# A transformer step on one core: four operand slots for one weight stream, whole-block low parts and bf16 lookups in the top-k search

**Trace summary.** How to read it: one execution, slowest core, us unless ns; L and a number is a source line. 1 busy time by engine, 2 the same in 40 slices (tenths; PEclk the granted TensorE clock), 3 DMA queues, 4 the chain that set the end, 5 groups by cost and what they waited for, 6 DMA issues and landing times.

```text
span 2356.3 us, 57212 instructions
## 1 busy us (share of the span) xinstructions
PE 2220.5 (94%) x18892; PEld 2105.3 (89%) x18892; DVE 1809.5 (77%) x4178; ACT 1197.0 (51%) x2404; POOL 250.2 (11%) x250
## 2 busy tenths in 40 slices
PE   5999899999999999999899888998989999999998
PEld 4888799898999999999798667998889999999997
DVE  3536569997998678887746655599989995788876
ACT  3324445455555555555456443455555554555554
POOL 2001003330000002210000110011200000022200
PEclk8989899999999999999899568999999999999999
DMA  9746469997566779986443224488876656789973
GB/s 334 252 175 229 164 202 361 347 367 262 170 190 178 249 237 318 321 290 226 147 144 117 64 92 142 131 268 271 294 234 190 188 171 218 243 302 321 312 230 135
DMA packets 200510, 535.36 MB, mean 227 GB/s; under 512 B 22337, under 2 KB 88065, under 8 KB 199265
## 3 DMA queue, kind: packets, MB, share of 16 engines
q1 hardware_dynamic: 165888, 401.81, 51.5%
q0 software_dynamic: 34528, 132.37, 16.7%
HBM read 489.88 MB, written 44.21 MB: 227 GB/s over the span
## 4 chain that ended last, share of the span: by engine, by line
PE 75%; DVE 20%; DMA 2%; ACT 2%; issue 1%; SPq 0%; DVEq 0%; ACTq 0%
PE ps L1558 22%; PE ps L1559 21%; PE ps L1560 21%; DVE spl L868 5%; PE ps L1940 4%; DVE big L1264 2%; DMA big<-in_ada_w 1%; DVE big L1360 1%; DVE big L1365 1%; DVE big L1363 1%; PE ps L1620 1%; PE ps L1842 1%; PE ps L1826 1%; PE ps L1604 1%; PE ps L1893 1%
## 5 line engine op out<-in xcount | busy, mean ns | idle before, releaser
L1558 PE MATMUL ps<-hs,spl 128*128 128x256 f32 (+1 forms) x4960 | 1445.2, 291 | 83.0 <-DVE hs L923 32.9
L1559 PE MATMUL ps<-hs,spl 128*128 128x256 f32 (+1 forms) x4960 | 1425.0, 287 | 0.0
L1560 PE MATMUL ps<-hs,spl 128*128 128x256 f32 (+1 forms) x4960 | 1420.8, 286 | 0.0
L544 ACT ACTIVATE spl<-raw 128x512 fp32r<-128x512 f32 x1240 | 777.4, 630 | 719.2 <-PE ps L1560 714.8
L868 DVE TENSOR_TENSOR spl<-raw,spl 128x512 fp32r<-128x512 f32 x1240 | 824.4, 687 | 372.6 <-ACT spl L544 360.7
L1558 PEld LDWEIGHTS ps<-hs,spl 128*128 128x128 f32 x4960 | 952.2, 192 | 129.0 <-issue 65.4
L1559 PEld LDWEIGHTS ps<-hs,spl 128*128 128x128 f32 x4960 | 951.5, 192 | 0.2
L1560 PEld LDWEIGHTS ps<-hs,spl 128*128 128x128 f32 x4960 | 947.7, 191 | 0.0
L661 ACT ACTIVATE acts<-ps 128x256 f32<-128x256 f32 x256 | 98.2, 384 | 171.5 <-PE ps L1560 170.2
L1426 DVE TENSOR_TENSOR oh<-rstd,choice 128x512 bf16<-128x512 bf16 x384 | 139.3, 417 | 0.0
L454 POOL DMA_INDIRECT big<-in_peer_v,row_of x48 | 67.5, 1407 | 581.4 <-DVE big L1491 313.5
(11 more groups left out here) (270 smaller groups left out, 1380.7 us busy)
## 6 DMA issues: line engine op xcount, KB each, us to landing
raw<-in_peer_u SPq DMA_DIRECT2D x256, 512.0 KB, 4.3
raw<-in_peer_v SPq DMA_DIRECT2D x256, 512.0 KB, 4.1
act_spill<-acts SPq DMA_DIRECT2D x256, 128.0 KB, 4.2
acts<-act_spill SPq DMA_DIRECT2D x256, 128.0 KB, 3.9
oh<-in_ada_w POOLq DMA_DIRECT2D x48, 512.0 KB, 6.4
big<-in_ada_w POOLq DMA_DIRECT2D x8, 2048.0 KB, 10.1
raw<-in_peer_wq SPq DMA_DIRECT2D x32, 512.0 KB, 3.5
raw<-in_hg_w_in SPq DMA_DIRECT2D x32, 512.0 KB, 3.5
```

The costliest lines, as they stand in the source:

```text
L544: act.activation(spl[:, slot % 2, 0, cols], raw[:, slot, cols], ACT.Copy).then_inc(high_ready, 1)
L1558: pe.matmul(out, spl[:, slot, 0, cols], high, start=start, stop=False, skip_group_check=True)
L1559: pe.matmul(out, spl[:, slot, 0, cols], low, start=False, stop=False, skip_group_check=True)
L1560: return pe.matmul(out, spl[:, slot, 1, cols], high, start=False, stop=stop, skip_group_check=True)
```

**Old kernel.**

- time, median of 3: 2364.46 us (2358.09 to 2364.71)
- the profiled execution's own time: 2358.09 us
- its span: 2356.3 us
- PE busy: 2220.5 us (94%)
- DVE busy: 1809.5 us (77%)
- ACT busy: 1197.0 us (51%)
- mean granted TensorE clock: 0.956
- chain that ended last: PE 75%, DVE 20%, DMA 2%, ACT 2%

**Task.**

```python
def _peer(h, wq, keys, u, v):          # 8 heads, 128 keys on each side
    q = (hb @ wq).reshape(T, PEER_HEADS, 2, PEER_DK // 2)
    s = jnp.einsum('thpc,hpkc->thpk', q, keys)
    v1, i1 = lax.top_k(s[:, :, 0], 16)
    v2, i2 = lax.top_k(s[:, :, 1], 16)
    comb = (v1[..., :, None] + v2[..., None, :]).reshape(T, PEER_HEADS, 256)
    vals, sel = lax.top_k(comb, 16)
    e1 = jnp.take_along_axis(i1, sel // 16, axis=-1)
    e2 = jnp.take_along_axis(i2, sel % 16, axis=-1)
    eid = e1 * N_KEYS + e2
    gate = jax.nn.softmax(vals, axis=-1)
    act = gelu(jnp.einsum('thkd,td->thk', u[eid], hb))
    return jnp.einsum('thk,thkd->td', gate * act, v[eid])
```

**Change tried.**

- The u stage has four operand slots. The two new ones, `tail`, are a buffer laid over the columns of `big` behind the gates; blocks with s = 0, 1 of each four use `spl` as before, blocks with s = 2, 3 use `tail`. ScalarE waits for the PE four blocks back instead of two, and makes high parts up to four blocks ahead instead of three.
- Since the tail is now in use during the whole u stage, the first four v rows are gathered after its last block instead of at blocks 96, 100, 104 and after the last one-hot product.
- Inside the search the low part of a block is one instruction of 1024 columns instead of two of 512. Elsewhere it stays in halves. The semaphore of the low parts is one that counts halves instead of two.
- In the search the index lookups (rank equal to 0..15, times index, sum) work on bf16 pairs instead of f32; the estimates for them go from 20 to 11 ns for each of their elements, `pace` goes from 2700 to 2490, and its count begins full, so that a first block is fed at once.

```diff
@@ -128,6 +127,8 @@
         def sem(name):
             return ctx.enter_context(nc.semaphore(name))
 
+        with nc.sbuf_tensor("front", [P, N_KEYS * T_PROMPT], F32), nc.sbuf_tensor("tail", [P, 2, 2, D_MODEL], F32R) as tail:
+            pass
         big = sb("big", [P, N_KEYS * T])
...
@@ -252,13 +252,16 @@
         score_size = [LISTS * P, LISTS * P, 4 * P]
         r3 = Region(r2.at)
         score_of = [r3.take(n // P, P) for n in score_size]
-        spare = r3.take(LISTS * P)
+        spare = r3.take(LISTS, P)
+        spare_pairs = spare[:, 0:LISTS // 2].rearrange("p l k -> p (l k)").bitcast(BF16)
         topv = r3.take(LISTS, TOPK)
         topi_u = r3.take(LISTS, TOPK).bitcast(U32)
-        topi = r3.take(LISTS, TOPK)
+        topi = r3.take(LISTS, TOPK).bitcast(BF16)
         pos_u = r3.take(P).bitcast(U32)
+        rank_at = r3.take(P).bitcast(BF16)
         half_u = r3.take(2, P).bitcast(U32)
         half = r3.take(2, P)
+        rank = rank_at.rearrange("p (q i j) -> p q i j", q=2, j=2)
         last = r3.take(P)
...
+        high_ready, low_ready, half_done = sem("high_ready"), sem("low_ready"), sem("half_done")
         rows_known, dot_made, out_added = sem("rows_known"), sem("dot_made"), sem("out_added")
...
+        def operand(name, s):
+
+            return tail[:, s - 2] if name[0] == "u" and s >= 2 else spl[:, s % 2]
+
         def after(name, i, s, ahead=1):
 
             if isinstance(i, int) and 4 * i + s + ahead >= COUNT[name]:
-                nxt = FOLLOWED.get(name)
-                return (SPLIT[nxt], FIRST[nxt] // 4) if nxt and 4 * i + s + ahead == COUNT[name] else None
-            return i * 4 + (SPLIT[name] + s + ahead), i + (FIRST[name] // 4 + (s + ahead) // 4)
+                nxt, n = FOLLOWED.get(name), 4 * i + s + ahead - COUNT[name]
+                return (SPLIT[nxt] + n, FIRST[nxt] // 4, nxt, n) if nxt and n < (2 if name[0] == "u" else 1) else None
+            return (i * 4 + (SPLIT[name] + s + ahead), i + (FIRST[name] // 4 + (s + ahead) // 4), name,
+                    4 * i + s + ahead if isinstance(i, int) else None)
 
...
@@ -476,11 +481,10 @@
                             if j >= U_SLOTS:
                                 pool.wait_ge(dot_made, PICKS * l + j - U_SLOTS + 1)
                             gather(u_row[j % U_SLOTS], t["u_rows"], j, u_landed[j % U_SLOTS])
-                    if e in V_ROW_AT:
-                        j = V_ROW_AT.index(e)
-                        gather(v_row[j], t["peer_v"], j, v_landed[j])
                 pool.wait_ge(hot_free, TURNS * (l + 1) + 2)
-                gather(v_row[V_SLOTS - 1], t["peer_v"], V_SLOTS - 1, v_landed[V_SLOTS - 1])
+                pool.wait_ge(half_done, 2 * (first + EXP))
+                for j in range(V_SLOTS):
+                    gather(v_row[j], t["peer_v"], j, v_landed[j])
                 pool.wait_ge(half_done, 2 * (SPLIT[f"v{l}"] + KC + 1))
...
-            def high_half(number, group, slot, part):
+            def high_half(number, group, name, n, slot, part):
 
                 act.wait_ge(raw_landed[slot], (group + 1) * 16)
-                if not (isinstance(number, int) and number < 2):
+                if name[0] == "u" and n in (2, 3):
+                    pass
+                elif name[0] == "u" and n not in (0, 1) or name[0] == "v" and n in (0, 1):
+                    act.wait_ge(half_done, number * 2 + (part - 7))
+                elif not (isinstance(number, int) and number < 2):
                     act.wait_ge(half_done, number * 2 + (part - 3))
                 cols = slice(HALF * part, HALF * part + HALF)
-                act.activation(spl[:, slot % 2, 0, cols], raw[:, slot, cols], ACT.Copy).then_inc(high_ready, 1)
...
+                act.activation(operand(name, slot)[:, 0, cols], raw[:, slot, cols], ACT.Copy).then_inc(high_ready, 1)
...
@@ -659,15 +663,16 @@
                     if not (isinstance(i, int) and i + before == 0):
                         act.wait_ge(act_stored[s], i * 16 + 16 * before)
                     act.activation(acts[:, s, 0:T_PROMPT], ps[:, s % 2, 0:T_PROMPT], ACT.Gelu).then_inc(gelu_ready, 1)
-                    split_high(name, i, s, ahead=2, parts=(1,))
+                    split_high(name, i, s, ahead=3, parts=(1,))
                     for g in turns:
                         act.wait_ge(hot_free, i * PER + (TURNS * l - LATE * PER + g + 3))
                         act.activation(gates[:, :, bass.ds(i * TOKENS + (4 * g - LATE * TOKENS), 4)],
                                        ps[:, 6 + g % 2, :].rearrange("p (j e) -> p e j", j=4), ACT.Copy).then_inc(gate_free, 1)
-                    split_high(name, i, s, ahead=3, parts=(0,))
+                    split_high(name, i, s, ahead=4, parts=(0,))
 
                 split_high(name, 0, 0)
-                split_high(name, 0, 0, ahead=2, parts=(0,))
+                split_high(name, 0, 0, ahead=2)
+                split_high(name, 0, 0, ahead=3, parts=(0,))
                 if l == 0:
...
@@ -700,19 +705,21 @@
                 weight_high(0)
 
                 def expert_out(i, s):
-                    split_high(f"v{l}", i, s)
+                    if not (isinstance(i, int) and i + s == 0):
+                        split_high(f"v{l}", i, s)
                     if not (isinstance(i, int) and 4 * i + s == EXP - 1):
                         act.wait_ge(half_done, i * 8 + 2 * (SPLIT[f"v{l}"] + s))
                         act.wait_ge(w_made, i * 4 + (EXP * l + s + 2))
...
@@ -860,18 +867,24 @@
 
...
-            def low(number, slot, parts=(0, 1)):
-
-                for part in parts:
+            def low(number, name, slot):
+
+                into = operand(name, slot)
+                for part in range(2):
                     dve.wait_ge(high_ready, number * 2 + (part + 1))
                     cols = slice(HALF * part, HALF * part + HALF)
-                    dve.tensor_tensor(spl[:, slot % 2, 1, cols], raw[:, slot, cols],
-                                      spl[:, slot % 2, 0, cols].bitcast(F32), ALU.subtract).then_inc(low_ready[part], 1)
-
-            def split_low(name, i, s):
+                    dve.tensor_tensor(into[:, 1, cols], raw[:, slot, cols], into[:, 0, cols].bitcast(F32), ALU.subtract).then_inc(low_ready, 1)
+
+            def low_whole(number, name, slot):
+
+                into = operand(name, slot)
+                dve.wait_ge(high_ready, number * 2 + 2)
+                dve.tensor_tensor(into[:, 1, :], raw[:, slot, :], into[:, 0, :].bitcast(F32), ALU.subtract).then_inc(low_ready, 2)
+
+            def split_low(name, i, s, whole=False):
 
                 if (nxt := after(name, i, s)) is not None:
-                    low(nxt[0], (s + 1) % 4)
+                    (low_whole if whole else low)(nxt[0], nxt[2], (s + 1) % 4)
...
@@ -1255,8 +1268,8 @@
 
             def topk(l):
 
-                fed, owed, dotted = [0], [0], [0]
-                pace = 2700
+                pace = 2490
+                fed, owed, dotted = [0], [pace], [0]
 
...
@@ -1266,7 +1279,7 @@
 
                 def feed():
 
-                    split_low(f"u{l}", fed[0] // 4, fed[0] % 4)
+                    split_low(f"u{l}", fed[0] // 4, fed[0] % 4, whole=True)
                     fed[0] += 1
...
@@ -1311,7 +1324,7 @@
                         ins = dve.max_index(topi_u[:, j, 8:16], topv[:, j, 8:16], sc2[:, j, :])
                         spend(390)
                     link(ins)
-                    dve.tensor_copy(topi[:, 0:lists], topi_u[:, 0:lists])
+                    dve.tensor_copy(topi[:, 0:lists].rearrange("p l (k j) -> p l k j", j=2), topi_u[:, 0:lists, :, None].broadcast_to([P, lists, TOPK, 2]))
 
...
@@ -1350,19 +1363,20 @@
                     link(dve.tensor_copy(half[:, :, 0:n], half_u[:, :, 0:n]))
                     a, b = half[:, 0, 0:n], half[:, 1, 0:n]
                     link(dve.scalar_tensor_tensor(out=last[:, 0:n], in0=a, scalar=8.0, in1=b, op0=ALU.is_ge, op1=ALU.mult))
-                    dve.tensor_tensor(a, a, last[:, 0:n], ALU.add)
-                    link(dve.tensor_tensor(b, b, last[:, 0:n], ALU.subtract))
+                    pairs, by_two = n // 2, "p (i j) -> p i j"
+                    dve.tensor_tensor(rank[:, 0, 0:pairs], a.rearrange(by_two, j=2), last[:, 0:n].rearrange(by_two, j=2), ALU.add)
+                    link(dve.tensor_tensor(rank[:, 1, 0:pairs], b.rearrange(by_two, j=2), last[:, 0:n].rearrange(by_two, j=2), ALU.subtract))
                     spend(3000)
-                    ti = topi[:, 0:lists].rearrange("p (h q) k -> p h q k", q=2)
-                    eq = spare[:, 0:n * TOPK].rearrange("p (i a) -> p i a", a=TOPK)
-                    by_head = spare[:, 0:n * TOPK].rearrange("p (h k a) -> p h k a", k=TOPK, a=TOPK)
+                    ti = topi[:, 0:lists].rearrange("p (h q) x -> p h q x", q=2)
+                    eq = spare_pairs[:, 0:n * TOPK].rearrange("p (i a j) -> p i a j", a=TOPK, j=2)
```

(63 more changed lines are left out.)

**Predicted.** It took VectorE to bound the two searches; 17 us (layer 1) + 3 (layer 0) + 3 (smoother handovers) - 2 (later gathers) = 21 us gained, giving 2343 us, between 2327 and 2355.

**After the run.** Run time went down by 1.5%.

The kernel after takes 2325.81 us (median, 2323.39 to 2329.43), the kernel before beside it 2361.28 us: a ratio of 0.985, 95% interval 0.9837 to 0.9863, so 32 to 38 us less.

A forecast was written before the change was run, and what follows sets the result against it.

The forecast's parts named there:

- bf16 lookups: In each search, eight operations of 2048 elements fall from 2286 ns: 8.5 us, plus about 1 us for the short tile.
- Whole-block low parts: In each search, 72 instructions of 1218 ns replace two of 684 ns each: 0.15 us apiece, 10.8 us in all.
- The forecast for layer 1, 17 us: In layer 1's search, nearly all of about 19 us of spared VectorE time is on the path: 17 us.
- VectorE is the limit of the search: In both searches VectorE is the limit, busy 49.5 of 50 us; in layer 1 the PE is still not afterwards.
- What the slots bring: Where the search hands over to the gates, four slots smooth the stalls: 1 to 2 us in each layer.
- Layer 0: 3 us forecast: In layer 0's search, VectorE's saving is mostly off the path, since PE matmuls fill most of 200 us: 3 us.
- The gathers moved to the start of the v stage: At the v stage's start, four v row gathers of 512 KB fall together, costing 1 us in each layer.
- The strongest counter-case: In both u stages, ScalarE waits for raw blocks before Gelus; 0.1 us on 256 blocks gives 2370 us; slower 0.05.

**Why the prediction was right about the direction and wrong in size.**

The measured gain is 35.5 us against 21 forecast, and three causes make it. Four operand slots, with the later gathers that they need, bring 15 to 16 us: put alone into the kernel before they took it from 2361.7 to 2346.3 us, and with bf16 lookups and halved low parts on both sides they took it from 2345.8 to 2330.1 us. The bf16 lookups with the shorter pace bring about 16 us as well: 2346.3 to 2330.1 us with four slots, 2362.5 to 2345.8 us with two. Whole-block low parts bring 4.3 us with four slots, 2330.1 to 2325.8 us, with two slots they cost 13.5 us, 2345.8 to 2359.2 us, and with four slots and f32 lookups they changed nothing clear of noise, 2346.3 to 2345.3 us; so the three do not simply add. (The count that sets when the next block is fed began full in the kernels with four slots and bf16 lookups or whole low parts, and at 0 in the others; it was not tried apart, and is part of the steps from 2346.3 and from 2345.8 to 2330.1 us.)

The forecast for layer 1, 17 us, looks good beside the 18.3 us by which its u stage shrank, but that is luck: the 17 us were to be VectorE's work, half of it whole low parts, and what made the 18.3 us was 4.9 us of slots, 11.0 us of lookups and pace, and 2.4 us of whole low parts.

- **VectorE is the limit of the search.** Right for layer 1 before and after: it is busy 49.5 and 49.3 of 50 us there. In layer 0 the PE became the limit, with no idle time left, as forecast.
- **What the slots bring: the step that failed.** The forecast gave four slots 3 us of smoother stalls where the search hands over to the gates, and took 2 us off for the later gathers, 1 us together; they brought 15 to 16 us. With the slots alone the u stages of layers 0 and 1 are 4.0 and 4.9 us shorter and the time behind the last Gelu 3.0 us; the rest is not placed (2.4 us of it lie ahead of the first Gelu, where the kernels differ by as much for no known reason). The starts of the Gelus of blocks 0, 24, 64 and 80 tell where in the u stage it is, in us:

| slots | low parts, lookups | layer 0: 0 to 24 | 24 to 64 | 64 to 80 | layer 1: 0 to 24 | 24 to 64 | 64 to 80 |
|---|---|---|---|---|---|---|---|
| 2 | halves, f32 (before) | 77.9 | 135.1 | 54.8 | 76.7 | 136.6 | 50.6 |
| 4 | halves, f32 | 78.2 | 135.3 | 50.4 | 73.7 | 135.8 | 49.5 |
| 2 | halves, bf16 | 78.0 | 131.2 | 53.9 | 74.2 | 127.0 | 51.8 |
| 4 | halves, bf16 | 78.3 | 130.4 | 50.5 | 69.5 | 127.8 | 50.7 |
| 4 | whole, bf16 (after) | 78.3 | 130.4 | 50.5 | 69.5 | 125.5 | 50.6 |

  In layer 0 the gain of the slots is at the place that the forecast named, the end of the search, but of 3.4 to 4.4 us instead of 1 to 2. The kernel before and the kernel with the slots alone over the same 16 blocks (span, then busy us and instructions of PE, PEld, DVE, ACT and POOL, granted clock, DMA share, GB/s):

```profile
537.00:592.00 55.00, 52.04 (x431) 49.16 (x432) 41.37 (x74) 30.01 (x65) 1.07 (x2) 1.00 0.75 243
```

```profile
535.00:585.00 50.00, 50.00 (x420) 48.00 (x420) 38.72 (x71) 28.09 (x63) 1.07 (x2) 1.00 0.78 268
```

  The PE's 3 us without work are gone. In layer 1, 3 to 5 us come in the first 24 blocks, which the forecast did not have at all, and about 1 us at the end of the search; how the first part comes about was not tried. In the middle of the layer 1 search, blocks 24 to 64, the slots change nothing that is the same in both pairs (0.8 us less, 0.8 us more): VectorE is full with either number of slots, and the longest wait of the PE for a low part is 1.6 us with either.
- **Whole-block low parts: 10.8 us in each layer was mis-sized.** Durations were subtracted, 2 x 684 less 1218 ns. From start to start the saving is 0.08 us a block (1.20 against 1.12 us), 5.8 us for 72 blocks. The search of layer 1 became 3.1 us shorter (224.2 to 221.1 us), that of layer 0 stayed at 234.0 us, and the kernel became 4.3 us faster. The Trainium skill, Vector Engine (DVE) Microarchitecture Reference, section 5.2 (Measured stream behaviour on trn2), has the fixed cost of one more instruction in a row at about 75 ns, measured there on integer streams; an estimate by that page's figure is 5.4 us a layer, and the trace agrees with the 75 ns (0.06 to 0.08 us).
- **Work saved is not time saved.** The forecast put nearly all of VectorE's saving in layer 1 on the path whatever the slots did. With two slots it was worth nothing when the low parts were whole: VectorE's waits for high parts grew from 12.1 to 24.9 us in the search of layer 1, and fell to 15.8 us when the low parts were halved again. A whole low part needs both halves of the high part, and the second half can be written only when the PE has read the whole slot; halves pass through as they are freed. The four slots are thus what makes this part of the change pay.
- **bf16 lookups.** The time saved on VectorE was right, 2286 to 1220 ns for each of eight operations, and so was its worth in layer 1: putting f32 back made the u stage 9.2 us longer, where the forecast had about 9 us. The Trainium skill, VectorE: DVE Perf Modes, in its side-by-side of 2048 elements, has 2293 and 1224 ns for the plain and the twofold rate; the trace agrees with both.
- **Layer 0: 3 us forecast, 8.7 us measured.** The 3.4 us of waits that the forecast read covered 200 us of the search and only what ended as a wait for a low part. Over 320 to 570 us the PE was idle for 5.9 us in the kernel before and not at all after, and it did 1996 and 2076 matmuls. By the table, 4.7 us of the 8.7 came between blocks 24 and 64, where the bf16 lookups bring 4.9 us, and 4.3 us between blocks 64 and 80, where the slots act. Putting f32 lookups back made the stage 8.9 us longer: the PE was idle for 3.4 us in each of these two stretches, 6.8 us in all, and its granted clock was 0.66 in one window of 5 us, which costs about 1.7 us more.
- **The gathers moved to the start of the v stage do not cost.** 1 us a layer was forecast; the time from layer 1's last Gelu to the end fell by 2 to 3 us in every kernel with four slots and later gathers (388.7 to 389.6 against 391.7 to 392.2 us). The windows show an exchange. The kernel before, at the handover of layer 1:

```profile
1960.00:1965.00 5.00, 4.56 (x39) 4.35 (x37) 1.91 (x3) 1.92 (x4) 0.94 (x1) 1.00 0.85 261
1965.00:1970.00 5.00, 0.06 (x1) 0.09 (x1) 1.40 (x4) 1.19 (x3) 0.00 (x0) 0.83 0.50 170
1970.00:1975.00 5.00, 5.00 (x24) 5.00 (x25) 2.44 (x5) 1.20 (x3) 0.00 (x0) 0.50 0.81 257
```

The kernel after, at the same place:

```profile
1935.00:1940.00 5.00, 3.50 (x29) 3.53 (x30) 3.42 (x7) 1.71 (x5) 3.53 (x4) 1.00 0.64 203
1940.00:1945.00 5.00, 5.00 (x44) 5.00 (x43) 2.75 (x5) 2.32 (x6) 0.74 (x1) 1.00 0.95 314
1945.00:1950.00 5.00, 3.44 (x27) 3.03 (x26) 1.96 (x4) 2.44 (x5) 0.00 (x0) 1.00 1.02 398
1950.00:1955.00 5.00, 3.90 (x32) 3.91 (x33) 3.39 (x8) 2.07 (x5) 0.00 (x0) 1.00 0.94 327
```

  Before, one gap of 5 us and then 5 us at half clock, 24 matmuls; after, the gathers fill the DMA engines (share 1.02) and the PE has several gaps of under 2 us, but the clock stays at 1.00. With the slots alone the clock did fall, to 0.66 in one window of 5 us there, and the end was no longer for it (388.7 us). Whether the slots or the later gathers broke up the long gap was not tried apart. Between the two u stages, where layer 0 has the same handover, nothing was gained by the slots alone (747.8 us in both).
- **The strongest counter-case**, ScalarE waiting for raw blocks ahead of the next Gelu, half happened: in the search of layer 1 ScalarE waits 40.2 us for blocks of u (24.8 and 15.4 us by the waits of the kernel after, 2.7 us before). It cost nothing that shows there, since the PE waited for VectorE's low parts (9.5 us) and not for the Gelu. In layer 0 it did cost in the kernels with four slots and f32 lookups, most in the one with whole low parts and pace 2700: at about 480 us ScalarE waited 2.4 us for a raw block before a copy that the PE needed, the PE stood for 2.1 us, and its granted clock was 0.82 and then 0.50 in the two windows of 5 us. In the kernel after the PE has no idle time in that search.

**What to carry to other kernels.**

Where an engine is 99% busy and feeds another, more slots between them brought nothing here in the middle of the stretch; what they brought came at its start, at its end and behind it, so read the gain of a deeper queue there. Measure the queue and the work each alone before summing savings, since one edit here was worth -13.5 or +4.3 us by the number of slots. Merging two instructions saves the distance between starts, not the difference of durations; read it off a timeline. And a larger grain (one low part for a whole block) needs a deeper queue, because it waits for all that a smaller grain would have waited for piece by piece.

**What the runs showed of the hardware.**

- Two VectorE instructions of 512 f32 columns in a row take 1.20 us from start to start of the next, one of 1024 columns 1.12 us, though the listed durations are 2 x 0.684 and 1.218 us.
- After idle times of the PE of about 2 us the granted clock fell in some places and not in others. With f32 lookups, four slots and pace 2700 a stall of 2.1 us in the search of layer 0 was followed by windows of 5 us at 0.82 and 0.50. At the start of layer 1's v stage a stall of 1.8 us was followed by 0.66 in the kernel with the slots alone, while the kernel after had stalls of 1.9, 1.2 and 1.5 us there and kept 1.00. What tells the cases apart was not tried.
